# Turning and normalising each attention head one step earlier in a software pipeline over three engines

### What does this kernel compute?

```python
def block_causal_attention(q, k, v, log_decay_cum):
    ...
    def one_block(args):
        qi, fi, i = args
        sc = jnp.einsum('bhqd,bhkd->bhqk', qi, k).astype(F32) * scale
        if fi is not None:
            sc = sc + fi[..., :, None] - log_decay_cum[:, :, None, :]
        qpos = i * ATTN_BLOCK + jnp.arange(ATTN_BLOCK)
        sc = jnp.where(kpos[None, :] <= qpos[:, None], sc, -jnp.inf)
        p = jax.nn.softmax(sc, axis=-1).astype(v.dtype)
        return jnp.einsum('bhqk,bhkd->bhqd', p, v)

def odd_mixer(x, w_in, fgate_b, q_norm_w, w_uq, kv_norm_w, w_ukv, w_out):
    ...
    o_fox = block_causal_attention(heads(qf, FOX_HEADS), heads(kf, FOX_HEADS), heads(vf, FOX_HEADS), fcum)
    ...
    o_mla = block_causal_attention(q, k, kv[..., MLA_NOPE:], None)
    return jnp.concatenate([o_fox, o_mla], axis=-1) @ w_out
```

### What was edited?

TensorE turns head a-1 and attends head a-2 at step a, instead of a-2 and a-3. ScalarE does the exponentials of head a first and then copies the turned block of head a-1; before, it copied head a-2 and then did the exponentials of head a. VectorE normalises head a right behind its own masking, instead of head a-1. The two heads' output is rounded and split (`o_hi`, `o_low`) at odd steps from 3 on instead of even steps from 4 on, and the list has no step ("att", 18). Work and operands of each instruction stay the same, and so do the buffers.

```diff
@@ ODD_STEPS
             ("mla", i) for i in range(5, 11)] + [("att", 8), ("rows", 0), ("att", 9), ("rows", 1), ("att", 10), ("att", 11),
-            ("att", 12), ("rows", 2), ("att", 13), ("att", 14), ("rows", 3), ("att", 15), ("att", 16), ("att", 17), ("att", 18)]
+            ("att", 12), ("rows", 2), ("att", 13), ("att", 14), ("rows", 3), ("att", 15), ("att", 16), ("att", 17)]
@@ TensorE
             def attention(a):
                 if a < 16:
                     scores(a)
-                if 2 <= a <= 17:
-                    turn_prob(a - 2)
-                if a >= 3:
-                    attend(a - 3)
+                if 1 <= a <= 16:
+                    turn_prob(a - 1)
+                if a >= 2:
+                    attend(a - 2)
@@ ScalarE
             def attention(a):
-                if 2 <= a <= 17:
-                    act.wait_ge(sem("prob_turned"), a - 1)
-                    if a >= 4:
-                        act.wait_ge(sem("attended"), a - 3)
-                    act.activation(prob_t[:, a % 2, :], PS[:, 2, 0:384], ACT.Copy).then_inc(sem("prob_t_ready"), 1)
                 if a < 16:
                     exps(a)
-                if a >= 4 and a % 2 == 0:
-                    o_hi((a - 4) // 2)
+                if 1 <= a <= 16:
+                    act.wait_ge(sem("prob_turned"), a)
+                    if a >= 3:
+                        act.wait_ge(sem("attended"), a - 2)
+                    act.activation(prob_t[:, (a - 1) % 2, :], PS[:, 2, 0:384], ACT.Copy).then_inc(sem("prob_t_ready"), 1)
+                if a >= 3 and a % 2:
+                    o_hi((a - 3) // 2)
                 if a in (7, 8, 12):
                     split(base + {7: 15, 8: 16, 12: 17}[a])
@@ VectorE
             def attention(a):
                 if a < 16:
                     masked(a)
-                if 1 <= a <= 16:
-                    normalised(a - 1)
-                if a >= 4 and a % 2 == 0:
-                    o_low((a - 4) // 2)
+                    normalised(a)
+                if a >= 3 and a % 2:
+                    o_low((a - 3) // 2)
                 if a in (7, 8, 12):
                     split(base + {7: 15, 8: 16, 12: 17}[a])
```

### What did one profiled run look like?

The page is one execution under the profiler, slowest core; times in us unless marked ns, Lnnn a source line. Parts: engine busy times, 40 slices in busy tenths (PEclk is TensorE's granted clock), DMA queues, the critical chain, the costliest instruction groups (busy, mean ns, idle before and its releaser), DMA issues.

```text
span 1018.2 us, 15132 instructions
## 1 busy us (share of the span) xinstructions
PE 963.6 (95%) x6565; PEld 879.3 (86%) x6565; DVE 644.9 (63%) x731; ACT 464.1 (46%) x550; POOL 62.2 (6%) x80
## 2 busy tenths in 40 slices
PE   3999969999999999999899999999899999999996
PEld 3999848999999899877689998998799888999884
DVE  2796687544444764466677978779766765455443
ACT  2655763443434464565634434345344534444342
POOL 3007000000000000030030100000000000000000
PEclk9999979999999999899999999999899999999998
DMA  9653336665656372321379999995565455565621
GB/s 203 213 166 125 125 124 210 204 194 179 194 179 196 118 226 79 114 83 57 112 235 344 377 323 338 319 340 181 157 207 197 125 173 192 176 204 170 203 83 42
DMA packets 122267, 190.51 MB, mean 187 GB/s; under 512 B 6567, under 2 KB 103065, under 8 KB 119129
## 3 DMA queue, kind: packets, MB, share of 16 engines
q1 hardware_dynamic: 116176, 157.00, 47.9%
q0 software_dynamic: 5648, 31.78, 9.2%
q10 hardware_dynamic: 376, 0.77, 0.2%
HBM read 188.48 MB, written 1.05 MB: 186 GB/s over the span
## 4 chain that ended last, share of the span: by engine, by line
PE 80%; DVE 10%; ACT 5%; DMA 2%; issue 2%; SPq 0%; DVEq 0%; POOL 0%; ACTq 0%
PE PS L554 15%; PE PS L556 15%; PE PS L555 15%; PE PS L561 10%; PE PS L563 9%; PE PS L562 9%; DVE lo L1519 4%; ACT hi L1106 2%; DMA raw<-even_w_in 2%; PE PS L682 1%; PE PS L647 1%; DVE r L1581 1%; PE PS L998 1%; PE PS L974 1%; ACT sq L1271 1%
## 5 line engine op out<-in xcount | busy, mean ns | idle before, releaser
L1519 DVE TENSOR_TENSOR lo<-raw,hi 128x2048 fp32r<-128x2048 f32 (+2 forms) x151 | 338.2, 2259 | 173.4 <-ACT hi L1106 173.1
L554 PE MATMUL PS<-x_hi,hi 128*128 128x256 f32 x1320 | 376.8, 285 | 10.5 <-DVE lo L1519 10.5
L555 PE MATMUL PS<-x_lo,hi 128*128 128x256 f32 x1320 | 374.2, 283 | 0.0
L556 PE MATMUL PS<-x_hi,lo 128*128 128x256 f32 x1320 | 374.1, 283 | 0.0
L1106 ACT ACTIVATE hi<-raw 128x2048 fp32r<-128x2048 f32 (+2 forms) x151 | 279.5, 1879 | 15.7 <-DMA raw<-even_w_in 15.7
L554 PEld LDWEIGHTS PS<-x_hi,hi 128*128 128x128 f32 x1320 | 253.5, 192 | 13.2 <-DVE lo L1519 11.2
L555 PEld LDWEIGHTS PS<-x_lo,hi 128*128 128x128 f32 x1320 | 253.6, 192 | 1.9 <-issue 0.5
L556 PEld LDWEIGHTS PS<-x_hi,lo 128*128 128x128 f32 x1320 | 253.5, 192 | 0.0
L561 PE MATMUL PS<-hi,hid_hi 128*128 128x512 f32 x352 | 142.1, 404 | 5.8 <-DVE lo L1519 5.4
L562 PE MATMUL PS<-lo,hid_hi 128*128 128x512 f32 x352 | 139.2, 396 | 0.0
L563 PE MATMUL PS<-hi,hid_lo 128*128 128x512 f32 x352 | 139.2, 396 | 0.0
(11 more groups left out here) (273 smaller groups left out, 836.5 us busy)
## 6 DMA issues: line engine op xcount, KB each, us to landing
raw<-ffn_w_gate SPq DMA_DIRECT2D x22, 1024.0 KB, 5.5
raw<-ffn_w_up SPq DMA_DIRECT2D x22, 1024.0 KB, 5.4
raw<-ffn_w_down SPq DMA_DIRECT2D x22, 1024.0 KB, 5.2
raw<-mlp_w_in SPq DMA_DIRECT2D x16, 1024.0 KB, 5.6
raw<-mlp_w_out SPq DMA_DIRECT2D x16, 1024.0 KB, 5.0
raw<-even_w_in SPq DMA_DIRECT2D x12, 1024.0 KB, 6.2
sq<-ada_w POOLq DMA_DIRECT2D x12, 1024.0 KB, 6.6
r<-ada_w POOLq DMA_DIRECT2D x12, 1024.0 KB, 6.9
```

The lines of the kernel that those rows point to most:

```text
L554: pe.matmul(dst, wh, hi, start=start, stop=False, skip_group_check=True)
L555: pe.matmul(dst, wh, lo, start=False, stop=False, skip_group_check=True)
L556: return pe.matmul(dst, wl, hi, start=False, stop=stop_, skip_group_check=True)
L1519: dve.tensor_tensor(split_view("lo", c), split_view("raw", c), split_view("hi", c).bitcast(F32), ALU.subtract)\
```

### What were the times without the change?

| what | value |
| --- | --- |
| median of three executions | 1020.0 us (1018.09 to 1021.09) |
| the profiled execution's own time | 1020.0 us |
| its span in the trace | 1018.2 us |
| busy, share of the span | TensorE 95%, VectorE 63%, ScalarE 46% |
| attention steps in the trace | about 402 to 504 us |
| 415 to 425 us: TensorE busy, granted clock | 8.80 us, 0.68 |
| 435 to 445 us: TensorE busy, granted clock | 8.34 us, 0.83 |
| 485 to 495 us: TensorE, VectorE, ScalarE busy | 8.94, 7.31, 6.66 us |
| 495 to 505 us: TensorE, VectorE, ScalarE busy | 8.05, 3.48, 5.22 us |

### What did the forecast say?

TensorE was taken as nearly gapless where projections or output rows lie between heads, a VectorE and ScalarE chain as pacing directly consecutive steps. Terms 2.3 - 0.4 + 0.5 and about 0.4 gave 2.8 us: 1022.8 us, range 1018.5 to 1027.0.

### Did it help?

Change in run time: +0.68%.

The changed kernel took 1026.11 us in the median (1022.43 to 1027.55, six executions), beside 1018.73 us (1017.25 to 1021.09) for the kernel before on the same chip: a ratio of 1.0068, interval 1.0051 to 1.0086. A second set of executions of the same pair gave 1.0076 (1.0049 to 1.0102). The profiled execution has a span of 1024.9 us instead of 1018.2 us.

The account below looks back on a forecast made before the run.

Parts of the forecast that it names:

- steps 11 to 14: VectorE's wait, once before and once behind the low split, starts a TensorE turn about 2.3 us later.
- VectorE's wait of 1.0 us: VectorE, inside its own step, waits for ScalarE's exponential pair between masking and normalising a head, about 1.0 us.
- The term for step 2: At step 2 VectorE's wait delays the norm's low part; query projection up to 1 us later, about half taken back.
- The dropped last step: After the last head's scores the chain is as long as before; one pair of attends spared, about 0.4 us.
- Steps 6 and 7: At steps 6 and 7 VectorE also leads; about 0.4 us slower, as an estimate.
- The gain that was held against it: Earlier normalising frees TensorE, dropped step counts fully, new wait stays hidden: faster, near 1016.5 us; chance 0.14.
- waits of 1.06 and 0.47 us: TensorE's existing waits: 1.06 us at steps 11 to 14, 0.47 us before head 14's turn.

Follow-up runs that it names:

- kernels with fills: Whole change plus 18 unused transposes ahead of head 14's scores: 1024.98 us; with 18 more ahead of the second norm's sums too: 1022.17 us.

### Why was the prediction right in direction and too small?

The forecast was 1022.8 us, slower by 2.8 us, and the kernel took 1026.11 us, slower by 0.68%. The range of 1018.5 to 1027.0 us held the time, and slower was right. The direction was a narrow call: the forecast lay only 0.27% over the time it started from, with the same chance, 0.43, for slower and for no change within 0.3%. The size was too small: 7.4 us against the kernel before on the same chip (1018.73 us), where 2.8 us were forecast. That the range still held owes something to its start from 1020.0 us, 1.3 us above that median.

**The main cause.** TensorE turns each head one step earlier than before, and the values it needs come out of a chain over VectorE and ScalarE that is now entirely inside one step: mask, exponentials (VectorE idle for 1.05 us meanwhile), normalise. The worst place is step 14. Between normalising head 12 and masking head 13 VectorE has a low split of 2.29 us, so the chain for head 13 starts late, and TensorE stands idle for 2.21 us ahead of its turning, where it waited 1.06 us before. Behind that wait its clock falls to 1.2 GHz and the next output rows run at half speed. From head 13's scores to the first output row behind the last head the kernel took 17.20 us instead of 14.59, in both traces of it. With only that split moved to a later step this part took 14.18 us, and the kernel 1022.29 us (ratio to the kernel before 1.0038 instead of 1.0068). So the split at this place is worth 3.0 us, and 2.61 of the 7.75 us lost in the attention steps lie here. The rest: 1.13 us between heads 8 and 13, 1.29 us between heads 1 and 3, and 2.72 us between heads 3 and 8.

**The step that was missing: the clock.** The prediction added up waits and took TensorE's instructions to last as long as before. For steps 11 to 14 it said 2.3 us, and 0.77 + 0.36 + (2.21 - 1.06) = 2.28 us were measured. The place and the mechanism were right; that the number fits so well is partly luck, as VectorE's wait of 1.0 us, counted once before and once behind the split, makes 2.0 us. But behind the longest wait the granted clock was 0.50 for about 3.4 us. With 18 unused transposes, about 2 us of work, put ahead of head 14's scores, the wait shrank to 0.29 and 0.34 us and the clock stayed at 1.00 in both traces with them. Head 13 was turned no earlier, and yet the stretch from head 13 on took 15.62 and 15.66 us instead of 17.20. The clock is thus worth 1.6 us here, more than the 1.15 us by which the wait had grown. The medians of the kernels with fills (1024.98 us with one, 1022.17 us with two) have intervals that overlap that of the change, so this rests on the traces.

The Trainium skill, "TensorE: Matmul & The Clock Gate", Part 1, says that a hardware monitor sets TensorE's clock to one of two rates by how busy the engine has been recently. By that rule a wait can cost more than its length, and this case's traces agree (0.50 behind a wait of 2.21 and of 2.25 us, 1.00 at the same place when it was filled).

The length of one wait doesn't decide it, though. In the kernel with only VectorE's order changed, TensorE waited 2.67 us ahead of the query projection, and in the one with one fill 2.24 us ahead of the second norm's sums, and behind both the clock was 1.00. Ahead of the first norm's sums it waited only 1.2 us, and behind that all seven traces have a low stretch. Which waits the clock answers to stays open.

**The term for step 2: right sign, wrong reason, too small.** The forecast was that VectorE's wait of 1 us would delay the norm's low part and with it the query projection by up to 1 us, half of it taken back. In the trace the low part ended at 431.09 us and TensorE's own step at 431.55, so TensorE didn't wait for it. It was late itself: an attend that used to come a step later now ran at step 2, in a half-clock stretch, from 423.60 to 425.07 us. Between the scores of heads 1 and 3 the kernel took 19.77 us instead of 18.48, so 1.3 us where 0.5 us were predicted. This is not a wait but work moved forward: one more head is turned and attended in this stretch, in which TensorE's only longer idle time is a wait of 1.2 us that both orders have.

The predicted wait did appear in the kernel in which only VectorE's order was changed, as 2.67 us, since there ScalarE still loaded a table (1.28 us) between VectorE's masking and the exponentials. The Trainium skill, "ScalarE: Activation LUTs", What ACT_TABLE_LOAD costs, gives about 1283 ns for the load itself, and the trace agrees with 1.28 us.

**The dropped last step: 0.4 us predicted, 0.12 us measured.** From head 15's scores to the first output row it was 6.61 us before and 6.49 us after, although one turning and one attend less are left to do there. As predicted, this tail is set by the chain from the last scores to the last output, and TensorE now waits 1.62 us in it for the last head's probabilities. So the work moved forward cost 1.3 us where TensorE was busy and saved 0.12 us where it was not. The prediction counted the saving at the end and left out its counterpart at the start.

**Steps 6 and 7: 0.4 us estimated.** From head 3 to 8 the kernel took 43.30 us in the trace in which this part had full clock, and 46.62 in the one with a 6.8 us low stretch. The kernel before took 43.90 with a low stretch of 3.4 us; taking half of what 6.8 us cost (3.2 us), it would be about 42.3 without it, an estimate. So the change costs about 1 us here by waits, and up to another 1.6 us by a longer low stretch in some executions. Whether the change makes that longer stretch more frequent wasn't settled: it was there in the first trace of the change and in the one with the split moved, and absent in the second trace of the change and in one with a fill at step 14 alone. The mean granted clock of the whole execution points that way without showing it: its median is 0.976 over 23 executions of the changed kernel, and 0.981 over 29 of the kernel before, on another chip.

**The gain that was held against it.** The other outcome named was a faster kernel, since the earlier normalising would free TensorE of its waits of 1.06 and 0.47 us. By itself it does: in the kernel with VectorE's order alone both waits are gone, and the part behind head 13 took 14.02 us, 0.57 less than before. With the whole change TensorE at the same time moves one step nearer to the producer, and the waits come back longer. (The time given for this outcome, near 1016.5 us, doesn't follow from its parts either: 1020.0 - 1.06 - 0.47 - 0.4 is 1018.1 us.) The kernel with VectorE's order alone was still slower than before (1021.22 us, ratio 1.0032, 1.0015 to 1.0050), mostly through the 2.67 us wait ahead of the query projection. So VectorE's wait inside its step is a cost of its own, and moving all three engines cost more than moving VectorE alone.

### What carries over to other kernels?

In a software pipeline over several engines the distance between producing and using a tile is what hides the chain between them; before shortening it, look for the step in which the longest in-order item (here a 2.3 us split on VectorE) sits between the two, and count the whole chain from its end. Work done a step earlier costs time at the start of the pipeline if the engine is busy there, and saves little at the end if a chain sets the pace there (1.3 us against 0.12 here). When TensorE gains a wait, look at the granted clock behind it, as a half-speed stretch can cost more than the wait has grown (1.6 us against 1.15 here). Some unused work put into one wait tells the clock's share from the wait's. Do it in more than one trace, since low stretches also come and go by themselves.

### What did the runs show of the hardware?

- A TensorE wait of 2.21 and of 2.25 us was followed by a granted clock of 0.50 for about 3.4 us; at the same place a wait of 1.06 us (kernel before), 0.77 us (split moved), and 0.29 and 0.34 us (filled) left it at 1.00. Adding 2 us of unused transposes shortened the stretch by 1.6 us.
- A longer wait doesn't always bring the low clock, and a shorter one can. Behind 2.67 us (ahead of the query projection) and 2.24 us (ahead of the second norm's sums) the clock was 1.00. Behind 1.2 us (ahead of the first norm's sums) all seven traces have a low stretch, of 3.4 us in two of them and 6.8 us in five.
- The same kernel doesn't fall to the low clock at the same places each time: behind the second norm one trace of the change has a low stretch of 6.8 us and the other none, worth 3.2 us. The 23 executions of the changed kernel spread from 1021.61 to 1029.33 us, and its three fastest (1021.61, 1022.43, 1022.77 us) have the highest mean clocks, 0.981 to 0.984. The Trainium skill, "TensorE: Matmul & The Clock Gate", Part 1, calls the number of slow matmuls at the start of a kernel run-variable. The traces show the same kind of variation in mid-kernel.
